# Gate and up of a dense feed-forward with token blocks as weights of the array, and a transpose of the products ahead of down

## The chip, the core and the metric

The kernel runs on one core of a Trainium2 chip. The metric is the device time of one execution in microseconds (us). Times of an execution agree within a few tenths of a per cent as a rule; the time before is the median of three runs. The profile is one execution, and its instructions are attributed to lines of the kernel (L726 is line 726).

## The reference

Two blocks follow each other on x of 256 tokens by 1024 columns, both with two layers, all in float32. The first block is a convolution and pooling mixer with a mixture of 32 experts; the change does not touch it. A layer of the second block is

```python
mod = c_act @ ada_w[l] + ada_b[l]          # nine vectors of 1024: sh1, sc1, g1, ... g3
h = rmsnorm(x, norm_pre[l, 0]) * (1.0 + sc1) + sh1
y = (silu(h @ w_gate[l, 0]) * (h @ w_up[l, 0])) @ w_down[l, 0]      # D_FF = 2816
x = x + 0.5 * g1 * rmsnorm(y, norm_post[l, 0])
...                                         # attention of two kinds
h = rmsnorm(x, norm_pre[l, 2]) * (1.0 + sc3) + sh3
y = (silu(h @ w_gate[l, 1]) * (h @ w_up[l, 1])) @ w_down[l, 1]
x = x + 0.5 * g3 * rmsnorm(y, norm_post[l, 2])
```

So there are four dense feed-forward stages: the first and second are the two of layer 0, the third and fourth those of layer 1. The modulation vectors of a layer come from a weight of 1024 x 9216.

## The kernel before

**Units and pieces.** A feed-forward stage runs over 11 units of 256 hidden columns. A unit's weights (gate, up: 1024 x 256 each; down: 256 x 1024) land in one of four slots of a ring in SBUF, 3 MB by three DMAs from the Sync engine's queue. A slot is filled anew once its user has released it. A unit is worked off in six pieces of 128 x 1024 values: four for gate and up (each holds two of the eight blocks of 128 rows, for both matrices), two for down (128 hidden rows each).

**Products in three terms.** TensorE multiplies in a rounded 4-byte format (fp32r). For float32's precision each factor is split in a high part (the value rounded to fp32r) and a low part (the value less its high part), and three products are added: high x high, high x low, low x high. For each weight piece ScalarE writes the high part (`high`, L1562) and VectorE the low part (`low`, L2051), into one of three slots of `wsp`. A slot is free when TensorE has used the piece that was there three pieces before (semaphore `wused`). The tokens' parts lie in `hsp`, turned, with 128 of the 1024 columns on the partitions and 256 tokens along the free axis.

**Gate and up (`gate_up`, L730).** Per piece and block k, for two halves c of the unit's 256 hidden columns and for gate and up (g), `thrice` (L722 to 728) issues three matmuls: a 128x128 block of weights is loaded in the array and the 256 tokens move. That is 96 matmuls of 256 columns per unit. Bank c of PSUM then holds gate (columns 0 to 255) and up (256 to 511) of 128 hidden columns, by tokens. ScalarE takes Silu of the gates (`gate_silu`, L1567), VectorE multiplies with up (`product`, L2060) into `silu`, ScalarE writes the product's high part (`high_act`, L1574) and VectorE its low part (`low_act`, L2065), into `asp`.

**Down (`down`, L745).** With the product by hidden columns on the partitions, blocks of 128 tokens of `asp` are loaded in the array, and 512 columns of the down weights move: 24 matmuls per unit into banks 4 to 7 (L753), in two halves, one per piece.

**Order.** Each engine works through its own list in order, written out by hand. TensorE: gate and up of units 0 and 1, down of unit 0, then eight times (`four`, two rounds of four): gate and up of unit j + 2, down of unit j + 1, and the modulation's sums; then the last gate and up, and down twice. Ahead of the last down it spreads the gate vector (`spread_gate`, L1245). In the loop ScalarE's list per unit is: high parts of pieces 13, 14 and 15 (numbered as in the first round), Silu, high part of piece 16, `high_act`, 17, 18. VectorE's is the same with low parts (13, 14, 15, product, 16, `low_act`, 17, 18).

**The modulation.** In stages one and three VectorE also multiplies one unit of modulation weights (1024 x 768) by the condition vector in each of the eight loop iterations: eight operations over 128 x 768 (`ada_unit`, L2009 and L2012), two before the low part of piece 13, three before 14, three before 15. TensorE adds them over the partitions with 12 small matmuls (`ada_sum`, L712) at the end of the iteration, and VectorE adds the bias (`ada_mod`, L2021) after the low part of piece 18. Stage two does three such units for the next layer, in its iterations 0, 3 and 6. Stage four does none.

Of the kernel before, what the change touches and what calls it, by code (L numbers as in the profile page):

```python
# [17 lines left out]
F32 = mybir.dt.float32  # L18
F32R = mybir.dt.float32r
ALU = mybir.AluOpType  # L20
# [3 lines left out]
P = 128  # L24
T = 256
# [116 lines left out]
SECOND = ("vec_t ada_acc ada_sum ada_mod ada_part hn h hl whi wlo wused sil act prod ph yq ysq sd px xsd dx xT "  # L142
# [11 lines left out]
def build(nc, a, out, scratch):  # L154
    with ExitStack() as ctx:
# [533 lines left out]
        def _(pe):  # L689
# [40 lines left out]
            def gate_up(at, count, ready=None, bank=0):  # L730


                for q in range(4):
                    pe.wait_ge(S.wlo, count + q + 1)
                    for k in (2 * q, 2 * q + 1):
                        if ready is not None:
                            pe.wait_ge(S.hl, ready + k + 1)
                        for c in range(2):
                            for g in range(2):
                                last = thrice(ps[:, bank + c, g * T:(g + 1) * T], (at + q) % SPLITS, q,  # L740
                                              lambda w: w[:, g, k % 2, c * P:(c + 1) * P],
                                              hsp[:, 0, k, :], hsp[:, 1, k, :],
                                              start=(k == 0 and g == 0), stop=(k == KD - 1))
                    last.then_inc(S.wused, 1)

# [502 lines left out]
            for l in range(L):  # L1248
                A = attention[l]
                for f in range(2):  # L1250
# [16 lines left out]
                    up(4, pb + 4, bank=2)  # L1267
                    dn(0, 8, pb + 8, base + 1, first=True)

                    def four(i):  # L1270
                        for j in range(4):
                            pe.wait_ge(S.prod, i * 4 + base + j + 2)
                            up(10 + 6 * j, i * 24 + pb + 10 + 6 * j)
                            dn(1 + j, 14 + 6 * j, i * 24 + pb + 14 + 6 * j, i * 4 + base + j + 2)
                            if f == 0:

                                pe.wait_ge(S.ada_mod, i * 4 + j + units_in(2) + MODS * l)
                                ada_sum(i * 4 + j + 12 * l, j % 2, 3)
                            elif more and 4 * i + j in AHEAD_AT:
                                u = AHEAD_AT[4 * i + j]  # L1280
                                ada_sum(9 + u, (9 + u) % 2, 3, u * AC)
# [6 lines left out]
                    pe.wait_ge(S.prod, base + 10)  # L1288
                    up(58, pb + 58)
                    dn(9, 62, pb + 62, base + 10)  # L1290
                    pe.wait_ge(S.prod, base + 11)
                    spread_gate(gate, 0)
                    if more:
                        pe.wait_ge(rows_in, 16 * (L * ROW_LOADS + (l + 2) * ROW_LOADS_2))
                        vectors(second, NR_2, NR_3, 2, n=2)
# [222 lines left out]
        def _(eng):  # L1518
# [50 lines left out]
            def high_act(slot, count, pieces=None):  # L1569

                eng.wait_ge(S.prod, count)
                if pieces is not None:
                    eng.wait_ge(S.wused, pieces)
                act_(asp[:, slot, 0], silu[:, slot, :, :], ACT.Identity).then_inc(S.ph, 1)  # L1574
# [204 lines left out]
            for l in range(L):  # L1779
                A = attention[l]  # L1780
                for f in range(2):
# [30 lines left out]
                    high_act(base % 2, base + 1)  # L1812
# [4 lines left out]
                    hi(10, 2, 0)  # L1817
                    high_act((base + 1) % 2, base + 2)
                    hi(11, 2, 1)
                    hi(12, 2, 2)  # L1820

                    def four(i):
                        for j in range(4):
                            e = 4 * i + j if f else j
                            hi(13 + 6 * j, 2 + e, 3, i)
                            hi(14 + 6 * j, 1 + e, 4, i)
                            hi(15 + 6 * j, 1 + e, 5, i)
                            gate_silu((base + j) % 2, i * 24 + pb + 14 + 6 * j)
                            hi(16 + 6 * j, 3 + e, 0, i)
                            high_act((base + j) % 2, i * 4 + base + 3 + j, i * 24 + pb + 10 + 6 * j)  # L1830
                            hi(17 + 6 * j, 3 + e, 1, i)
                            hi(18 + 6 * j, 3 + e, 2, i)
# [10 lines left out]
                    hi(64, 10, 4)  # L1843
                    high_act((base + 10) % 2, base + 11, pb + 58)
                    hi(65, 10, 5)
# [146 lines left out]
        def _(eng):  # L1992
# [70 lines left out]
            def low_act(slot, count):  # L2063
                eng.wait_ge(S.ph, count)
                v_.tensor_tensor(asp[:, slot, 1], silu[:, slot, :, :], asp[:, slot, 0].bitcast(F32), ALU.subtract  # L2065
                                 ).then_inc(S.act, 1)
# [418 lines left out]
            for l in range(L):  # L2485
# [4 lines left out]
                for f in range(2):  # L2490
# [58 lines left out]
                    low_act(base % 2, base + 1)  # L2549
# [5 lines left out]
                    low_act((base + 1) % 2, base + 2)  # L2555
                    lo(11, 2, 1)
                    if f:
                        gate_spread(64, 0.5, 112)
                    lo(12, 2, 2)

                    def four(i):
                        for j in range(4):
# [14 lines left out]
                            lo(16 + 6 * j, 3 + e, 0, i)  # L2577
                            low_act((base + j) % 2, i * 4 + base + 3 + j)
                            lo(17 + 6 * j, 3 + e, 1, i)
# [16 lines left out]
                    lo(64, 10, 4)  # L2596
                    low_act((base + 10) % 2, base + 11)
                    lo(65, 10, 5)
# [310 lines left out]
```

## Time and profile before

| what | value |
|---|---|
| runs | 2092.07, 2092.76, 2099.22 us; median 2092.76 |
| profiled execution | 2098.92 us, span 2097.2 us, granted clock 0.971 over all |
| busy share of the span | TensorE 95%, weight loads 77%, VectorE 62%, ScalarE 35%, GpSimd 3% |
| moved by DMA | 547 MB, 261 GB/s over the span |
| feed-forward stages | 1021 to 1230, 1352 to 1558, 1561 to 1771, 1895 to 2085 us |

Times in the rows are from the span's start. PE is TensorE's matmuls, PEld its weight loads (they overlap matmuls), DVE VectorE, ACT ScalarE, SP the Sync engine. A matmul's duration covers its way through the array; the next one starts long before its end, so costs are read from starts. What stands behind an arrow is what ended an engine's idle time.

### The profile page before, as it was taken

The numbers are of one execution on the slowest core, as the hardware profiler recorded it, in microseconds if no ns is written. First come the engines' busy times: TensorE is split into PE (matmuls) and PEld (weight loads), VectorE is DVE, ScalarE is ACT, GpSimd is POOL, SyncE is SP. The second block draws the span as 40 slices with busy tenths as digits, with TensorE's granted clock in tenths as the row PEclk, the third lists the DMA queues.
The fourth block names the chain that finished last, engine by engine and source line by source line (L and its number), as shares of the span: only waits on it lengthen the run. The fifth ranks groups of instructions, "written<-read, shape, count | busy, mean of one in ns | idle before, by whom it ended". The sixth has DMA issues, their size and how long they took to land.

```text
span 2097.2 us, 30480 instructions
## 1 busy us (share of the span) xinstructions
PE 1996.5 (95%) x12003; PEld 1621.1 (77%) x12003; DVE 1291.3 (62%) x2022; ACT 726.6 (35%) x1230; POOL 70.4 (3%) x111
## 2 busy tenths in 40 slices
PE   4989899999899899999899999999999999999998
PEld 3878755554788755555799988899989998988997
DVE  6889323333899513333688865776657887576455
ACT  2021212221202212221543465544464335555444
POOL 0201000000021000000000002100000000110000
PEclk7999799999999899999999999999999999999999
DMA  8938789996959779998689963467665997515651
GB/s 313 374 101 312 310 349 370 368 362 259 319 176 335 315 293 370 367 371 309 232 308 330 329 161 96 139 230 273 236 215 202 335 332 214 141 61 181 221 181 41
DMA packets 266961, 547.03 MB, mean 261 GB/s; under 512 B 31042, under 2 KB 187212, under 8 KB 242252
## 3 DMA queue, kind: packets, MB, share of 16 engines
q1 hardware_dynamic: 266828, 545.19, 72.7%
q8 instruction: 91, 1.49, 0.3%
q14 instruction: 42, 0.34, 0.1%
HBM read 544.08 MB, written 4.22 MB: 261 GB/s over the span
## 4 chain that ended last, share of the span: by engine, by line
PE 69%; DVE 19%; issue 4%; ACT 3%; SPq 3%; DMA 2%; POOL 0%; DVEq 0%; POOLq 0%; ACTq 0%
PE ps L829 11%; PE ps L753 9%; DVE arena L2130 6%; PE ps L781 6%; DVE acc L2012 6%; PE ps L726 6%; PE ps L728 6%; PE ps L727 6%; PE ps L914 5%; PE ps L695 5%; DVE wsp L2051 2%; SPq L430 2%; PE ps L898 1%; PE ps L712 1%; ACT wsp L1562 1%
## 5 line engine op out<-in xcount | busy, mean ns | idle before, releaser
L2051 DVE TENSOR_TENSOR wsp<-ring,wsp 128x1024 fp32r<-128x1024 f32 x264 | 321.8, 1224 | 185.6 <-ACT wsp L1562 178.5
L726 PE MATMUL ps<-hsp,wsp 128*128 128x256 f32 x1408 | 402.0, 285 | 5.3 <-DVE hsp L2528 3.1
L727 PE MATMUL ps<-hsp,wsp 128*128 128x256 f32 x1408 | 399.3, 284 | 0.0
L728 PE MATMUL ps<-hsp,wsp 128*128 128x256 f32 x1408 | 399.3, 284 | 0.0
L1562 ACT ACTIVATE wsp<-ring 128x1024 fp32r<-128x1024 f32 x264 | 278.1, 1057 | 334.7 <-PE ps L728 245.1
L695 PE MATMUL ps<-arena,ring 128*128 128x256 f32 x1280 | 285.2, 384 | 4.5 <-PE ps L695 2.8
L726 PEld LDWEIGHTS ps<-hsp,wsp 128*128 128x128 f32 x1408 | 270.6, 192 | 8.3 <-DVE wsp L2051 3.9
L695 PEld LDWEIGHTS ps<-arena,ring 128*128 128x128 f32 x1280 | 245.2, 193 | 39.7 <-issue 5.0
L727 PEld LDWEIGHTS ps<-hsp,wsp 128*128 128x128 f32 x1408 | 270.7, 192 | 0.7
L728 PEld LDWEIGHTS ps<-hsp,wsp 128*128 128x128 f32 x1408 | 270.7, 192 | 0.0
L753 PE MATMUL ps<-wsp,asp 128*128 128x512 f32 x1056 | 254.9, 394 | 1.7 <-DVE wsp L2051 0.2
L829 PE MATMUL ps<-ring,hpick 128*64 128x512 f32 x1024 | 232.9, 609 | 6.3 <-issue 6.3
L753 PEld LDWEIGHTS ps<-wsp,asp 128*128 128x128 f32 x1056 | 194.4, 188 | 49.0 <-DVE wsp L2051 9.7
L2012 DVE SCALAR_TENSOR_TENSOR acc<-ring,cvec,acc 128x768 f32<-128x768 f32 x217 | 221.0, 1018 | 11.2 <-DVE wsp L2051 3.6
L829 PEld LDWEIGHTS ps<-ring,hpick 128*64 128x64 f32 x1024 | 75.4, 141 | 156.4 <-issue 156.4
L2324 DVE SCALAR_TENSOR_TENSOR x<-ps,mod,x 128x256 f32<-128x256 f32 x256 | 106.6, 478 | 96.7 <-PE ps L899 95.4
L2387 DVE TENSOR_REDUCE rt<-ps 64x1 f32<-64x2 f32 x64 | 10.1, 157 | 210.4 <-PE ps L856 209.3
L2130 DVE SCALAR_TENSOR_TENSOR arena<-arena,vec 128x256 f32<-128x256 f32 x240 | 129.2, 538 | 8.6
L914 PE MATMUL ps<-ring,turned_e 128*64 128x512 f32 x512 | 119.2, 608 | 0.0
L781 PE MATMUL ps<-epick,hth 128*128 128x256 f32 x256 | 84.0, 424 | 4.2 <-ACT hpick L1633 2.7
L1619 ACT ACTIVATE silu_e<-ps 128x256 f32<-128x256 f32 x32 | 12.3, 383 | 218.0 <-PE ps L829 218.0
L2378 DVE TENSOR_TENSOR y_low<-ps,y_high 128x512 fp32r<-128x512 f32 x64 | 44.3, 692 | 68.6 <-ACT y_high L1612 68.6
(254 smaller groups left out, 2576.3 us busy)
## 6 DMA issues: line engine op xcount, KB each, us to landing
ring<-in_w_expert_gate_dram SPq DMA_DIRECT2D x64, 1024.0 KB, 8.7
ring<-in_w_expert_up_dram SPq DMA_DIRECT2D x64, 1024.0 KB, 10.8
ring<-in_w_expert_down_dram SPq DMA_DIRECT2D x64, 1024.0 KB, 7.8
ring<-in_ada_w_dram SPq DMA_DIRECT2D x48, 1152.0 KB, 9.3
ring<-in_ffn_w_gate_dram SPq DMA_DIRECT2D x44, 1024.0 KB, 11.8
ring<-in_ffn_w_up_dram SPq DMA_DIRECT2D x44, 1024.0 KB, 13.7
ring<-in_ffn_w_down_dram SPq DMA_DIRECT2D x44, 1024.0 KB, 5.2
ring<-in_w_ada_dram SPq DMA_DIRECT2D x32, 1152.0 KB, 11.2
```

Source lines behind the costliest of these rows:

```text
L695: last = mm(dst, wk(k), rhs(k), start=(k == 0), stop=(k == n - 1))
L726: mm(dst, hi, v_hi, start=start, stop=False, skip_group_check=True)
L727: mm(dst, hi, v_lo, start=False, stop=False, skip_group_check=True)
L728: return mm(dst, lo, v_hi, start=False, stop=stop, skip_group_check=True)
L753: last = mm(yps(hf, dh), tok, w[:, wide_cols(dh)], start=start, stop=(final and c == 1 and tok is t_lo), skip_group_check=True)
L781: last = mm(dst, src, epick[:, half % 2, hf, :], start=(part == 0 and hf == 0 and k % 2 == 0), stop=(part == 1 and hf == TH - 1), skip_gro ...
L829: last = mm(ps[halves(t), i % 2, :], hpick[:, m % 2, k, i % 2 * P + CAP * t:i % 2 * P + CAP * (t + 1)], w3(unit)[:, 0:2, k, :], start=(k = ...
L914: last = mm(ps[halves(t), 4 + dh, :], turned_e[:, i % 2, c, halves(t)], wdown(unit)[:, c, wide_cols(dh)], start=(c == 0), stop=(c == 1))
L1562: act_(split_part(at % SPLITS, 0, n), piece(unit, n), ACT.Identity).then_inc(S.whi, 1)
L2012: last = v_.scalar_tensor_tensor(acc[:, slot, :], w[:, k, :], cond[:, k:k + 1], acc[:, slot, :], ALU.mult, ALU.add)
L2051: v_.tensor_tensor(split_part(at % SPLITS, 1, n), piece(unit, n), split_part(at % SPLITS, 0, n, F32), ALU.subtract).then_inc(S.wlo, 1)
L2130: last = v_.scalar_tensor_tensor(cv[:, c, :], vpad[:, c, j:j + T], vB[:, j * KC + c:j * KC + c + 1], cv[:, c, :], ALU.mult, ALU.add)
```

## The change

Gate and up now load blocks of 128 tokens (`hsp`) in the array and let 512 weight columns move, 256 of gate and 256 of up, into one bank per half of the tokens: 48 matmuls per unit. The Silu and the product keep their shapes, but the product now has tokens on the partitions. So a new step of TensorE, `turn_unit`, waits for the product and transposes its four 128x128 blocks into a free bank (bank 2, for unit 0 bank 0). `high_act` waits for that (semaphore `turn`) and reads the bank, and so does `low_act`. On TensorE `turn_unit` of a unit stands where the wait for the product was, ahead of the next gate and up; for unit 0 it stands in the middle of unit 1's gate and up. On ScalarE and VectorE `high_act` and `low_act` move by one piece, from behind piece 16 to behind piece 17 (and likewise at a stage's start and end).

```diff
@@ -139,7 +139,7 @@
          "upad pooled yb_t yb ya_t ya mix o_t xm").split()
 EXPERTS = ("log_t log lexp ht_t hth htl sel rank route gsel gath_t gath gathl cs_t cs_m cs upd dnd sil act at_t at "
            "selt_t selt yh yl sc_t xs xd wrank wsel wgt_t wgt wgath_t wgath wcs yg").split()
-SECOND = ("vec_t ada_acc ada_sum ada_mod ada_part hn h hl whi wlo wused sil act prod ph yq ysq sd px xsd dx xT "
+SECOND = ("vec_t ada_acc ada_sum ada_mod ada_part hn h hl whi wlo wused sil act prod turn ph yq ysq sd px xsd dx xT "
           "dg rep gr").split()
 ATTENTION = "mm qk vv S sc nm e p T pt pv y inv h hn hl whi wlo wused yl sqv ssum gsd oev yc".split()
 
@@ -727,7 +727,7 @@
                 mm(dst, hi, v_lo, start=False, stop=False, skip_group_check=True)
                 return mm(dst, lo, v_hi, start=False, stop=stop, skip_group_check=True)
 
-            def gate_up(at, count, ready=None, bank=0):
+            def gate_up(at, count, ready=None, bank=0, between=None):
 
 
                 for q in range(4):
@@ -735,13 +735,25 @@
                     for k in (2 * q, 2 * q + 1):
                         if ready is not None:
                             pe.wait_ge(S.hl, ready + k + 1)
-                        for c in range(2):
-                            for g in range(2):
-                                last = thrice(ps[:, bank + c, g * T:(g + 1) * T], (at + q) % SPLITS, q,
-                                              lambda w: w[:, g, k % 2, c * P:(c + 1) * P],
-                                              hsp[:, 0, k, :], hsp[:, 1, k, :],
-                                              start=(k == 0 and g == 0), stop=(k == KD - 1))
+                        hi, lo = (split_part((at + q) % SPLITS, part, q)[:, :, k % 2, :] for part in range(2))
+                        for hf in range(TH):
+                            t_hi, t_lo = (hsp[:, part, k, hf * P:(hf + 1) * P] for part in range(2))
+                            dst = ps[:, bank + hf, :]
+                            mm(dst, t_hi, hi, start=(k == 0), stop=False, skip_group_check=True)
+                            mm(dst, t_hi, lo, start=False, stop=False, skip_group_check=True)
+                            last = mm(dst, t_lo, hi, start=False, stop=(k == KD - 1), skip_group_check=True)
                     last.then_inc(S.wused, 1)
+                    if q == 1 and between is not None:
+                        between()
+
+            def turn_unit(slot, count, bank):
+
+                pe.wait_ge(S.prod, count)
+                for c in range(2):
+                    for hf in range(TH):
+                        last = pe.transpose(ps[:, bank, c * T + hf * P:c * T + (hf + 1) * P],
+                                            silu[:, slot, hf, c * P:(c + 1) * P], ident[:])
+                last.then_inc(S.turn, 1)
 
             def down(at, count, slot, first, final):
 
@@ -1264,12 +1276,12 @@
                         pe.wait_ge(S.prod, base)
                     up = gate_up
                     up(0, pb, KD * F)
-                    up(4, pb + 4, bank=2)
+                    up(4, pb + 4, bank=2, between=lambda: turn_unit(base % 2, base + 1, 0))
                     dn(0, 8, pb + 8, base + 1, first=True)
 
                     def four(i):
                         for j in range(4):
-                            pe.wait_ge(S.prod, i * 4 + base + j + 2)
+                            turn_unit((base + j + 1) % 2, i * 4 + base + j + 2, 2)
                             up(10 + 6 * j, i * 24 + pb + 10 + 6 * j)
                             dn(1 + j, 14 + 6 * j, i * 24 + pb + 14 + 6 * j, i * 4 + base + j + 2)
                             if f == 0:
@@ -1285,12 +1297,13 @@
                     else:
                         with pe.Fori(0, 2) as i:
                             four(i)
-                    pe.wait_ge(S.prod, base + 10)
+                    turn_unit((base + 9) % 2, base + 10, 2)
                     up(58, pb + 58)
                     dn(9, 62, pb + 62, base + 10)
-                    pe.wait_ge(S.prod, base + 11)
+                    turn_unit((base + 10) % 2, base + 11, 2)
                     spread_gate(gate, 0)
                     if more:
+                        pe.wait_ge(S.act, base + 11)
                         pe.wait_ge(rows_in, 16 * (L * ROW_LOADS + (l + 2) * ROW_LOADS_2))
                         vectors(second, NR_2, NR_3, 2, n=2)
                     dn(10, 64, pb + 64, base + 11, final=True)
@@ -1566,12 +1579,12 @@
                 eng.wait_ge(S.wused, count)
                 act_(silu[:, slot, :, :], ps[:, bank:bank + 2, 0:T], ACT.Silu).then_inc(S.sil, 1)
 
-            def high_act(slot, count, pieces=None):
-
-                eng.wait_ge(S.prod, count)
+            def high_act(slot, count, pieces=None, bank=2):
+
+                eng.wait_ge(S.turn, count)
                 if pieces is not None:
                     eng.wait_ge(S.wused, pieces)
-                act_(asp[:, slot, 0], silu[:, slot, :, :], ACT.Identity).then_inc(S.ph, 1)
+                act_(asp[:, slot, 0], ps[:, bank, :].rearrange("p (c t) -> p c t", c=2), ACT.Identity).then_inc(S.ph, 1)
 
             def windows():
                 for w in range(WINDOWS_MAX):
@@ -1809,14 +1822,14 @@
                     hi(5, 1, 1)
                     gate_silu(base % 2, pb + 4)
                     hi(6, 1, 2)
-                    high_act(base % 2, base + 1)
+                    high_act(base % 2, base + 1, bank=0)
                     hi(7, 1, 3)
                     hi(8, 0, 4)
                     hi(9, 0, 5)
                     gate_silu((base + 1) % 2, pb + 8, bank=2)
                     hi(10, 2, 0)
+                    hi(11, 2, 1)
                     high_act((base + 1) % 2, base + 2)
-                    hi(11, 2, 1)
                     hi(12, 2, 2)
 
                     def four(i):
@@ -1827,8 +1840,8 @@
                             hi(15 + 6 * j, 1 + e, 5, i)
                             gate_silu((base + j) % 2, i * 24 + pb + 14 + 6 * j)
                             hi(16 + 6 * j, 3 + e, 0, i)
+                            hi(17 + 6 * j, 3 + e, 1, i)
                             high_act((base + j) % 2, i * 4 + base + 3 + j, i * 24 + pb + 10 + 6 * j)
-                            hi(17 + 6 * j, 3 + e, 1, i)
                             hi(18 + 6 * j, 3 + e, 2, i)
                     if f:
                         four(0)
@@ -1841,8 +1854,8 @@
                     hi(63, 9, 5)
                     gate_silu((base + 10) % 2, pb + 62)
                     hi(64, 10, 4)
+                    hi(65, 10, 5)
                     high_act((base + 10) % 2, base + 11, pb + 58)
-                    hi(65, 10, 5)
                     table(ACT.Sqrt)
                     keep_gate(gate, 0)
                     both(root_down(j0 + 1))
@@ -2060,10 +2073,10 @@
                 v_.tensor_tensor(silu[:, slot, :, :], silu[:, slot, :, :], ps[:, bank:bank + 2, T:2 * T], ALU.mult
                                  ).then_inc(S.prod, 1)
 
-            def low_act(slot, count):
+            def low_act(slot, count, bank=2):
                 eng.wait_ge(S.ph, count)
-                v_.tensor_tensor(asp[:, slot, 1], silu[:, slot, :, :], asp[:, slot, 0].bitcast(F32), ALU.subtract
-                                 ).then_inc(S.act, 1)
+                v_.tensor_tensor(asp[:, slot, 1], ps[:, bank, :].rearrange("p (c t) -> p c t", c=2),
+                                 asp[:, slot, 0].bitcast(F32), ALU.subtract).then_inc(S.act, 1)
 
             def copy_vectors(V, n_a, n_b, bank, n=1):
                 eng.wait_ge(V.vec_t, n)
@@ -2546,16 +2559,16 @@
                     lo(5, 1, 1)
                     gate_and_up(0)
                     lo(6, 1, 2)
-                    low_act(base % 2, base + 1)
+                    low_act(base % 2, base + 1, 0)
                     lo(7, 1, 3)
                     lo(8, 0, 4)
                     lo(9, 0, 5)
                     gate_and_up(1)
                     lo(10, 2, 0)
-                    low_act((base + 1) % 2, base + 2)
                     lo(11, 2, 1)
                     if f:
                         gate_spread(64, 0.5, 112)
+                    low_act((base + 1) % 2, base + 2)
                     lo(12, 2, 2)
 
                     def four(i):
@@ -2575,8 +2588,8 @@
                             lo(15 + 6 * j, 1 + e, 5, i)
                             gate_and_up(2 + j, i * 4)
                             lo(16 + 6 * j, 3 + e, 0, i)
+                            lo(17 + 6 * j, 3 + e, 1, i)
                             low_act((base + j) % 2, i * 4 + base + 3 + j)
-                            lo(17 + 6 * j, 3 + e, 1, i)
                             lo(18 + 6 * j, 3 + e, 2, i)
                             if f == 0:
                                 mod2(i * 4 + AHEAD + j)
@@ -2594,8 +2607,8 @@
                     lo(63, 9, 5)
                     gate_and_up(10)
                     lo(64, 10, 4)
+                    lo(65, 10, 5)
                     low_act((base + 10) % 2, base + 11)
-                    lo(65, 10, 5)
                     if more:
                         keep_ahead(12, 3)
                         copy_vectors(second, NR_2, NR_3, 2, n=2)
```

## Rows read from the trace of the kernel before

**Rows 1.** The page, chain of work that ended last, shares by engine

```profile
PE 69%; DVE 19%; issue 4%; ACT 3%; SPq 3%; DMA 2%; POOL 0%; DVEq 0%; POOLq 0%; ACTq 0%
```

**Rows 2.** Windows: length; busy PE, PEld, DVE, ACT, POOL; clock; DMA; GB/s

```profile
1181.77:1200.49 18.72, 18.63 (x133) 17.30 (x133) 16.02 (x17) 7.37 (x8) 0.00 (x0) 1.00 0.95 336
1948.52:1965.50 16.98, 16.98 (x122) 16.03 (x121) 8.65 (x8) 7.37 (x8) 0.00 (x0) 1.00 0.69 223
...
1021.00:1230.00 209.00, 206.56 (x1451) 191.06 (x1451) 167.02 (x187) 91.01 (x116) 0.00 (x0) 1.00 0.86 291
```

**Rows 3.** The chain in order of time (start, length, what), stages two, four

```profile
1549.75 1.72 PE ps L1245 x4
...
1926.23 5.47 PE ps L753 x24
1943.21 5.47 PE ps L753 x24
```

**Rows 4.** Order of time on TensorE, stage four (start, length, instruction)

```profile
1926.07 5.63 PE L753 MATMUL ps<-wsp,asp 128*128 128x512 f32 x24
1931.54 0.28 PE L726 MATMUL ps<-hsp,wsp 128*128 128x256 f32 x1
```

**Rows 5.** The chain in order of time, one unit of stage one

```profile
1163.02 3.06 PE ps L753 x12
1166.07 1.23 PE ps L712 x12
...
1170.33 1.07 ACT wsp L1562
1171.42 1.24 DVE wsp L2051
...
1181.77 1.43 PE ps L753 x5
```

**Rows 6.** Order of time on VectorE, the same unit

```profile
1163.18 0.69 DVE L2060 TENSOR_TENSOR silu<-silu,ps 128x512 f32<-128x512 f32 x1 [0.22 <-DVE wsp L2051]
...
1165.53 0.69 DVE L2065 TENSOR_TENSOR asp<-silu,asp 128x512 fp32r<-128x512 f32 x1
1166.13 2.35 DVE L2051 TENSOR_TENSOR wsp<-ring,wsp 128x1024 fp32r<-128x1024 f32 x2
...
1169.12 1.02 DVE L2012 SCALAR_TENSOR_TENSOR acc<-ring,cvec,acc 128x768 f32<-128x768 f32 x1
1171.42 1.22 DVE L2051 TENSOR_TENSOR wsp<-ring,wsp 128x1024 fp32r<-128x1024 f32 x1 [1.28 <-ACT wsp L1562]
```

**Rows 7.** Order of time on TensorE, transposes of FP32 blocks

```profile
1010.79 0.82 PE L1220 MATMUL ps<-ident,x 128*128 128x128 f32 x6
1012.11 1.31 PE L1220 MATMUL ps<-ident,x 128*128 128x128 f32 x10 [0.50 <-DVE x L2324]
1013.26 2.84 PE L1228 MATMUL ps<-ident,ones 128*128 128x128 f32 x24
```

**Rows 8.** Order of time on ScalarE, the unit of stage one

```profile
1163.29 1.06 ACT L1562 ACTIVATE wsp<-ring 128x1024 fp32r<-128x1024 f32 x1 [2.47 <-DMA ring<-in_ffn_w_up_dram]
1164.26 0.62 ACT L1574 ACTIVATE asp<-silu 128x512 fp32r<-128x512 f32 x1
1164.78 1.05 ACT L1562 ACTIVATE wsp<-ring 128x1024 fp32r<-128x1024 f32 x1
...
1178.97 0.60 ACT L1567 ACTIVATE silu<-ps 128x512 f32<-128x512 f32 x1 [1.82 <-PE ps L728]
```

**Rows 9.** The chain in order of time, down in stage two

```profile
1406.19 3.02 PE ps L753 x12
```

**Rows 10.** Order of time on TensorE, start of stage two

```profile
1355.92 5.47 PE L1236 MATMUL ps<-std,x 128*128 128x128 f32 x32 [2.10 <-DVE std L2449]
...
1368.90 0.39 PE L726 MATMUL ps<-hsp,wsp 128*128 128x256 f32 x1 [0.44 <-DVE wsp L2051]
```

**Rows 11.** Windows: start of stage two

```profile
1350.00:1366.00 16.00, 12.81 (x91) 12.08 (x90) 10.70 (x21) 12.14 (x27) 0.00 (x0) 0.89 0.91 326
```

## Prediction

> **What bounds the kernel now.** I read the page's chain first: TensorE holds 69% of it, VectorE 19% [rows 1]. Shares over 2097 us hide stages, so next come windows over the four feed-forward stages (1021-1230, 1352-1558, 1561-1771 and 1895-2085 us, together 815 us; the change touches nothing else) and over single units [rows 2]. The first stage has TensorE busy for 207 of 209 us and VectorE for 167; one unit there has VectorE at 16.0 of 18.7 us, one of stage four at 8.7 of 17.0, both with TensorE granted its full clock, 1.00 (2.4 GHz).
>
> A stage is eleven units. In stage four the period of a unit is 1943.21 - 1926.23 = 16.98 us on the chain [rows 3], the 24 down matmuls take 1931.54 - 1926.07 = 5.47 us from start to start [rows 4], and what is left, 11.51 us, is 96 gate-and-up matmuls. No wait stands in it: TensorE alone bounds that stage. In stages one and three the period is 1181.77 - 1163.02 = 18.75 us, and the chain [rows 5] passes through three engines: second half of down (3.06), the 12 small sums of the modulation (1.23), the first piece of gate-and-up, then ScalarE's split of piece 13 (1170.33), VectorE's (1171.42), and from there only VectorE until the second half of the next down can start (1181.77). VectorE's order [rows 6] shows why: between the low parts it accumulates a whole unit of modulation weights (8 operations of about 1.0 us). TensorE waits about 0.26 us per unit for it (3.0 for a half that takes 2.74 undisturbed), so here both engines are nearly late, and VectorE's in-order queue sets the end.
>
> **The change part by part.**
>
> *Gate and up.* The 96 matmuls of 256 columns (lines 726 to 728) become 48 of 512 columns. Today's cost is 11.51 / 96 = 0.1199 us each. The 512-column price stands in the down matmuls, which have the same operand type, a 128x128 token block as weights and 512 weight columns moving: 5.47 / 24 = 0.228 us [rows 4]. 48 x 0.228 = 10.94 us, a saving of 0.57 us per unit. Bounds: nothing saved if 512 columns cost twice 0.1199; 0.57 is the other end, since this row is the same shape. I take 0.57.
>
> *Four transposes per unit.* New on TensorE, FP32, 128x128. Ten such transposes stood back to back from 1012.11 until the next work at 1013.26: 0.115 us each [rows 7]. The whole ten took 1.31 us, so the last alone 1.31 - 9 x 0.115 = 0.27. From below, six in 0.82 us less that 0.27, over five gaps: 0.11; from above 0.27, if none overlapped. I take 4 x 0.115 = 0.46 us. So a unit bound by TensorE gains 0.57 - 0.46 = 0.11 us. The Trainium skill, "TensorE: Matmul & The Clock Gate", "Part 4: PE-mode transpose", prices a transpose at about 275 ns within a kernel: that is this trace's duration of one (270), while the pitch is 115, and by the section's figure four would take 1.1 us (the third rival works the same case from rows).
>
> *Where the turned product is split.* ScalarE's high part and VectorE's low part (lines 1574, 2065) now read PSUM after the transposes. VectorE's product (line 2060) reads 512 PSUM columns in 0.69 us, as long as the low part from SBUF alone [rows 6], and ScalarE's Silu takes 0.60 from PSUM against 0.62 from SBUF [rows 8]: I cost the source at nothing, bounds -0.02 to +0.02.
>
> *The new wait, stages one and three.* Before, high part and low part of the product ran right after the product, under the first half of down: ScalarE at 1164.26, VectorE at 1165.53, long before anything needed them. Now they wait for the transposes, which TensorE issues only after the second half of down and the 12 sums. Behind ScalarE's waiting high part stands the split of piece 18; behind VectorE's low part stand the low part of piece 18, the modulation result, the next unit's first two modulation operations and then piece 13, the one that starts VectorE's long stretch.
> Count from the start of the second half of down (1163.02). The sums end and gate-and-up starts at 4.15 (1167.17). The last transpose now starts at 4.15 + 3 x 0.115 = 4.50 and reaches ScalarE 0.32 later (0.28 drain, 0.04 reaction): 4.82. High part: the next ScalarE instruction starts 0.52 after it (1164.26 to 1164.78): 5.34. Split of piece 18, and VectorE 1.09 behind (1170.33 to 1171.42): 6.43. From the start of that low part to the end of the second modulation operation VectorE takes 2.87 today (1167.27, half of the pair at 1166.13, to 1170.14): 9.30. Only then comes piece 13, which starts at 8.40 today. It is 0.90 us later, the 10.35 us from there to the next second half (1171.42 to 1181.77) do not shrink, so the period grows by 0.90 us. The idle 1.28 us that VectorE has before piece 13 today is what is used up.
> Bounds: TensorE's own path to piece 13 becomes 4.15 + 0.46 + 12 x 0.228 + 0.28 + 1.09 = 8.72, so at least +0.32 even if the splits cost nothing; with transposes at 0.27 it is +1.37. What is saved in gate-and-up after its first piece buys nothing here: TensorE meets the second half at 4.15 + 0.46 + 10.94 + 2.74 = 18.29 and waits till 19.65, 1.3 us per unit. The weight DMA keeps step: ScalarE's wait for the landed unit [rows 8] recurs with the period, since its slot is freed by piece 13's low part.
> Eight iterations per stage: 8 x 0.90 = 7.2.
>
> *Stage two* has three units with modulation ahead of time; the same stretch decides there (second half of down 3.02 instead of 2.74 [rows 9]), without the sums before it. Order as above without them and without the modulation result: 0.85 later. 3 x 0.85 = 2.55, and five other loop units at -0.11 = -0.55.
>
> *Start of a stage.* Units 0 and 1 would gain 2 x 0.57 - 0.46 = 0.68. Piece 2 still starts when its low part is there (1368.90 [rows 10]), which takes the gain of the first two pieces, and ScalarE now holds piece 7 behind the transposes in the middle of unit 1 (they start at about 1379.8; high part 1380.5, piece 7 split 1381.0, low 1382.1 to 1383.4; TensorE there at 1383.0): 0.4 us of waiting. About 0.3 gained is left.
> *End of a stage.* One gate-and-up less 0.57, two turns 0.92: +0.35. The last split (0.32 + 0.52 + 0.7 = 1.6 us behind the last transpose) hides under the gate's spreading matmuls (1.72 us [rows 3]); without that cover 1.6 us per stage would be added.
>
> **Sum.** Stages one and three: 7.2 - 0.3 + 0.35 = 7.25 each, 14.5. Stage two: 2.55 - 0.55 - 0.3 + 0.35 = 2.05. Stage four: 8 x -0.11 - 0.3 + 0.35 = -0.83. Together +15.7 us. The profiled execution took 2098.92 (span 2097.2 and 1.7 around it), so 2114.6 in its terms. It lies 6.2 above the median of the runs, 2092.76, at the slow end of 2092.07 to 2099.22; on the median the forecast is 2108.5 us, 0.75% slower.
>
> **The rivals.**
> 1. *VectorE's slack swallows the wait* (not slower). Place: piece 13 in stages one and three. For it: VectorE is busy only 16.0 of 18.7 us per unit [rows 2]. Then TensorE alone sets the end: 0.26 us of waiting goes and 0.11 is gained, -0.37 x 19 units = -7.0, with five units of stage two and stage four (-1.4): -8.4, 2084.4 us. It decides if piece 13's low part starts by 8.0 us after the second half of down, 0.4 earlier than now; against it, TensorE's path alone makes it 8.72.
> 2. *Only TensorE's path counts*, because the high and low parts find room: +0.32 x 19 = 6.1, less 1.4 as above and about zero for starts and ends: +4.9, 2097.7 us. Against it: the order in which both engines hold them is written in the code.
> 3. *Transposes cost their duration.* 0.47 us more before the last start in 19 units, 0.63 more in the other 25: 8.9 + 15.8 = +24.7 on the forecast, 2133 us. Against it stand the ten at 0.115. By the Trainium skill's section cited above this case has the same size.
> 4. *The new wait lowers the clock.* Granted is 1.00 in the units now [rows 2]; in 1350-1366, which has a 2.1 us wait, it is 0.89 [rows 10, 11]. Were that so in the 16 loop units of stages one and three, 0.11 x 16 us each, +28: 2137 us. Against it: the new wait is 1.3 us.
>
> **How the numbers follow.** Forecast 0.72, with its own range 2102 to 2115 (0.6 to 1.1 us per loop unit, and the runs' own spread); rival 1 0.07, rival 2 0.11, rival 3 0.05, rival 4 0.05. About 0.5% (10.5 us) can be told from no change: slower begins at 2103.2, faster below 2082.3. Slower: nearly all of the forecast, rivals 3 and 4, 0.79. Same: rival 2, most of rival 1, a corner of the forecast, 0.17. Faster 0.04. The range takes in rival 2's bound below and, above, the forecast on the profiled execution's level with 1.37 us per unit in part: 2097 to 2122.
>
> **What would show it.** Gate-and-up matmuls 0.228 us apart, 48 per unit; four transposes about 0.115 apart. Stage four's period at 16.87. In stages one and three a period near 19.65, ScalarE's high part released by a transpose, VectorE idle 1.5 us ahead of the low part and none before piece 13, TensorE waiting over 1 us in the middle of down. It is wrong if that period is below 19.0 or above 20.2, or if stage four moves by more than 3 us.

## The result and the profile after

The changed kernel takes 2114.86 us against 2096.93 us before (medians of six runs each), a ratio of 1.0091, 95% interval 1.0072 to 1.0109. A control, run later beside the kernel before, gave 1.0084 (1.0067 to 1.0101). It is slower, by 14 to 23 us; the forecast was +15.7 us.

The profiled execution took 2118.37 us, span 2116.6, 19.4 above the span before. Not all of that is the change. The transposes of x that open the second block started at 1010.8 us before and at 1014.7 us after, and in a second profile of the same changed kernel (span 2103.1) at 1002.7 us, with no changed instruction ahead of them. From there to the end it is 1086.4 us before, 1101.9 and 1100.4 us after: +15.5 and +14.0. The table splits it by the chain, from down of unit 0 to down of unit 9 in each stage (nine periods):

| stage | before | after | difference | forecast for the same part |
|---|---|---|---|---|
| one | 167.21 | 172.89 | +5.7 | +7.1 |
| two | 157.83 | 158.96 | +1.1 | +1.9 |
| three | 166.76 | 172.99 | +6.2 | +7.1 |
| four | 152.82 | 151.24 | -1.6 | -1.0 |

The second profile of the changed kernel gives 172.96, 158.96, 173.01 and 151.24. Together these loops are 11.5 us longer in both profiles, where +15.1 was forecast; the rest of the +15.5 and +14.0 lies outside the loops and is taken up in the last section.

Stage four first, the part that TensorE alone bounds. The chain (start, length, what), against [rows 3]:

```profile
1946.82 5.44 PE ps L765 x24
1963.63 5.44 PE ps L765 x24
```

The period is 16.81 us, before 16.98. In order of time on TensorE, against [rows 4]:

```profile
1952.10 0.60 PE L754 MATMUL ps<-ident,silu 128*128 128x128 f32 x4
1952.46 0.48 PE L742 MATMUL ps<-wsp,hsp 128*128 128x512 f32 x1
...
1963.47 0.84 PE L765 MATMUL ps<-wsp,asp 128*128 128x512 f32 x3
```

Four transposes start the next work 0.36 us later, and 48 matmuls of 512 columns fill the 11.01 us to the next down.

Now a unit of stage one. The chain, against [rows 5]:

```profile
1171.28 3.01 PE ps L765 x12
1174.29 1.23 PE ps L712 x12
1175.52 0.51 PE ps L754 x4
...
1176.55 1.06 ACT wsp L1575
...
1189.50 1.24 DVE wsp L2064
...
1190.78 0.50 PE ps L765
```

The period is 1190.78 - 1171.28 = 19.50 us. Gate-and-up is no longer on the chain: from the sums it goes to the transposes, to ScalarE's list and then to VectorE. VectorE in order of time, against [rows 6] (in brackets the idle time ahead of an instruction and what ended it):

```profile
1172.04 2.35 DVE L2064 TENSOR_TENSOR wsp<-ring,wsp 128x1024 fp32r<-128x1024 f32 x2
1176.68 0.69 DVE L2078 TENSOR_TENSOR asp<-ps,asp 128x512 fp32r<-128x512 f32 x1 [2.29 <-ACT asp L1587]
1177.63 1.23 DVE L2064 TENSOR_TENSOR wsp<-ring,wsp 128x1024 fp32r<-128x1024 f32 x1 [0.25 <-ACT wsp L1575]
1178.77 0.16 DVE L2034 TENSOR_TENSOR mod<-ps,vec 128x6 f32 x1
...
1179.49 1.02 DVE L2025 SCALAR_TENSOR_TENSOR acc<-ring,cvec,acc 128x768 f32<-128x768 f32 x1
1180.43 1.22 DVE L2064 TENSOR_TENSOR wsp<-ring,wsp 128x1024 fp32r<-128x1024 f32 x1
```

The 1.28 us that VectorE stood idle ahead of piece 13 (now 1180.43) are gone; 2.29 us of idle time stand ahead of the product's low part instead. ScalarE shows what it waits for, against [rows 8], and TensorE where it pays:

```profile
1176.05 0.60 ACT L1587 ACTIVATE asp<-ps 128x512 fp32r<-128x512 f32 x1 [3.46 <-PE ps L754]
```

```profile
1171.28 3.01 PE L765 MATMUL ps<-wsp,asp 128*128 128x512 f32 x12 [1.18 <-DVE wsp L2064]
1174.13 1.39 PE L712 MATMUL ps<-ones,acc 128*128 128x1 f32 x12
1175.38 0.64 PE L754 MATMUL ps<-ident,silu 128*128 128x128 f32 x4
```

TensorE stands 1.18 us in the middle of this down, and about as long in that of each other unit with modulation work. Over the run the idle time ahead of down matmuls is 20.8 us, where it was 1.7 us.

### The profile page after: what moved, and what is told of

Read it like the earlier page. It is cut to its first block, busy times and chain, and to the rows that moved or that the text cites. A ratio compares the mean times of both kernels' runs of the same rounds, so it can differ in the third digit from the quotient of the medians.

```text
span 2116.6 us, 26585 instructions
## 1 busy us (share of the span) xinstructions
PE 1992.2 (94%) x10067; PEld 1527.6 (72%) x10067; DVE 1292.2 (61%) x2022; ACT 724.6 (34%) x1230; POOL 70.4 (3%) x111
## 4 chain that ended last, share of the span: by engine, by line
PE 64%; DVE 22%; issue 6%; ACT 4%; SPq 2%; DMA 1%; POOL 0%; DVEq 0%; ACTq 0%; POOLq 0%
PE ps L841 11%; PE ps L765 9%; DVE acc L2025 7%; DVE arena L2143 6%; PE ps L793 6%; PE ps L695 6%; PE ps L926 5%; PE ps L742 4%; PE ps L744 4%; PE ps L743 4%; DVE wsp L2064 3%; ACT wsp L1575 2%; PE ps L712 2%; PE ps L910 1%; SPq L430 1%
## 5 line engine op out<-in xcount | busy, mean ns | idle before, releaser
L742 PE MATMUL ps<-wsp,hsp 128*128 128x512 f32 x704 | 279.7, 397 | 6.6 <-DVE hsp L2541 3.1
L744 PE MATMUL ps<-wsp,hsp 128*128 128x512 f32 x704 | 274.7, 390 | 0.0
L743 PE MATMUL ps<-wsp,hsp 128*128 128x512 f32 x704 | 274.2, 389 | 0.0
L765 PE MATMUL ps<-wsp,asp 128*128 128x512 f32 x1056 | 253.0, 392 | 20.8 <-DVE wsp L2064 20.8
L742 PEld LDWEIGHTS ps<-wsp,hsp 128*128 128x128 f32 x704 | 132.2, 188 | 38.0 <-DVE wsp L2064 8.6
L744 PEld LDWEIGHTS ps<-wsp,hsp 128*128 128x128 f32 x704 | 132.1, 188 | 28.4
L743 PEld LDWEIGHTS ps<-wsp,hsp 128*128 128x128 f32 x704 | 132.4, 188 | 26.0
## 6 DMA issues: line engine op xcount, KB each, us to landing
ring<-in_ffn_w_up_dram SPq DMA_DIRECT2D x44, 1024.0 KB, 13.9
```

Of the source, the lines that this page charges most:

```text
L742: mm(dst, t_hi, hi, start=(k == 0), stop=False, skip_group_check=True)
L743: mm(dst, t_hi, lo, start=False, stop=False, skip_group_check=True)
L744: last = mm(dst, t_lo, hi, start=False, stop=(k == KD - 1), skip_group_check=True)
L765: last = mm(yps(hf, dh), tok, w[:, wide_cols(dh)], start=start, stop=(final and c == 1 and tok is t_lo), skip_group_check=True)
```

## The experiments

All ratios are to the kernel before, run beside it on the same chip, with 95% intervals. "The four loops" are the sum of the table above: 644.6 us before, 656.1 in the changed kernel. Two theories stood against each other. The queue theory: in stages one and three the end is set by the in-order lists of ScalarE and VectorE, which now hold piece 18, the modulation and piece 13 behind the transposes. The occupancy theory: the four transposes and the reads from PSUM cost by themselves, wherever they stand.

**Gate and up alone.**

```diff
 def turn_unit(slot, count, bank):
     pe.wait_ge(S.prod, count)
-    (four transposes, S.turn)
 def high_act(slot, count, pieces=None, bank=2):
-    eng.wait_ge(S.turn, count)
+    eng.wait_ge(S.prod, count)
-    act_(asp[:, slot, 0], ps[:, bank, :]...
+    act_(asp[:, slot, 0], silu[:, slot, :, :]...
```

> The gate-and-up half of the change alone: the changed kernel without the transposes; the splits read the product from SBUF as soon as it is there. It leaves out that the product is turned, so down multiplies the wrong way round. Queue theory: nothing waits any more behind the sums, TensorE's path to piece 13 is 2.85 + 1.25 + 2.73 + 1.39 = 8.22, period of stages one and three 18.57 (before 18.72), stage four 5.44 + 10.93 = 16.37 (before 16.98): 0.6 us in each of 28 units and 0.15 in 16, about 18 to 19 us less than before, ratio 0.991. If 512 columns cost the same per column as 256, stage four stays at 16.98 and the ratio is 1.000.

Ratio 0.9915 (0.9896 to 0.9933), median 2075.66 us. The chain, two units each of stages one and four (down is L760 there):

```profile
1151.64 3.01 PE ps L760 x12
1170.26 3.06 PE ps L760 x12
...
1938.74 5.44 PE ps L760 x24
1955.06 5.44 PE ps L760 x24
```

Periods 18.62 and 16.32, where 18.57 and 16.37 were expected. So the wider matmuls pay: 48 of them take 16.32 - 5.44 = 10.88 us, 0.227 each, against 11.51 for 96. The transposes in place cost 16.81 - 16.32 = 0.49 us per unit, most of these 0.63 us: 0.36 is their own, and 0.13 is lost in the 48 matmuls behind them (11.01 us instead of 10.88).

**Transposes ahead of the sums.**

```diff
 up(10 + 6 * j, ...)
 dn(1 + j, ...)
+turn_unit((base + j + 2) % 2, i * 4 + base + j + 3, 2)
 if f == 0:
     ada_sum(...)
-turn_unit(...)          # was at the start of the next iteration
```

> The changed kernel with the four transposes of a unit issued right behind its predecessor's down, ahead of the 12 modulation sums instead of behind them. Queue theory (stages one and three are set by VectorE's and ScalarE's in-order lists, which stand behind the transposes): the high part of the product starts 1.25 us earlier, piece 13's low part is then late by TensorE's path only (8.66 us after the second half of down instead of 9.15), period 19.0 instead of 19.50, 16 units, about 8 us less than the changed kernel: near 2107, still slower than before. Occupancy theory (the transposes' own TensorE time and the new PSUM reads cost, wherever they stand): the same 12 sums and four transposes lie between down and gate-and-up, so period 19.50 and about 2115 as in the changed kernel.

Ratio 1.0051 (1.0035 to 1.0068). The chain has

```profile
1159.95 3.03 PE ps L765 x12
1178.98 3.02 PE ps L765 x12
```

a period of 19.03 us, 0.47 less than the changed kernel's, with the same instructions on every engine. Occupancy can't explain that; the place in the order does. The four loops are 6.4 us shorter than the changed kernel's (about 8 expected).

**The splits behind piece 18.**

```diff
 hi(17 + 6 * j, 3 + e, 1, i)
-high_act(...)
 hi(18 + 6 * j, 3 + e, 2, i)
+high_act(...)
 ...
 lo(17 + 6 * j, 3 + e, 1, i)
-low_act(...)
 lo(18 + 6 * j, 3 + e, 2, i)
 if f == 0:
     mod2(i * 4 + AHEAD + j)
+low_act(...)
```

> The changed kernel with the product's high part behind piece 18 on ScalarE and its low part behind piece 18 and the modulation result on VectorE. Queue theory: piece 18 no longer waits for the transposes, piece 13 is late by TensorE's path alone (8.66), period 19.0, and 0.4 us less in the three modulation units of stage two: about 9 us less than the changed kernel, near 2106. Occupancy theory: no change, period 19.50, about 2115.

Ratio 1.0031 (1.0013 to 1.0049). The chain, and VectorE's start of piece 13:

```profile
1177.41 3.01 PE ps L765 x12
1196.40 3.02 PE ps L765 x12
```

```profile
1182.82 0.69 DVE L2078 TENSOR_TENSOR asp<-ps,asp 128x512 fp32r<-128x512 f32 x1
...
1186.04 1.23 DVE L2064 TENSOR_TENSOR wsp<-ring,wsp 128x1024 fp32r<-128x1024 f32 x1 [0.95 <-ACT wsp L1575]
```

The period is 18.99 us. The low part follows at once on VectorE, and ahead of piece 13 VectorE waits for ScalarE's part again, that is for TensorE's path, 8.63 us after the second half of down (expected 8.66). The four loops are 8.6 us shorter than the changed kernel's (about 9 expected). The medians of this run and the one before lie 6 us apart, of which the loops give 2.2; the rest was not traced.

**Only VectorE's low part behind piece 18**, ScalarE's list as in the changed kernel (the second half of the last diff).

> The changed kernel with only VectorE's low part of the product moved behind piece 18 and the modulation result; ScalarE's list stays. Queue theory: piece 18's high part is as late as before (ScalarE's list holds it), so VectorE idles until 6.35 us and then has the low part (0.65 us) between the modulation result and the next modulation operations, in the stretch that decides: piece 13 at 9.8, period 20.1, 0.6 us more per unit: about 10 us slower than the changed kernel, near 2125. Occupancy theory: no change, about 2115.

Ratio 1.0137 (1.0112 to 1.0162), the slowest of all.

```profile
1163.17 3.01 PE ps L765 x12
1183.27 3.02 PE ps L765 x12
```

```profile
1169.53 1.23 DVE L2064 TENSOR_TENSOR wsp<-ring,wsp 128x1024 fp32r<-128x1024 f32 x1 [3.23 <-ACT wsp L1575]
...
1170.74 0.68 DVE L2078 TENSOR_TENSOR asp<-ps,asp 128x512 fp32r<-128x512 f32 x1
...
1172.92 1.22 DVE L2064 TENSOR_TENSOR wsp<-ring,wsp 128x1024 fp32r<-128x1024 f32 x1
```

The period is 20.10 us. Piece 18 is held in ScalarE's list as before (VectorE idles 3.23 us for it), and the low part, which stood in that idle time, now stands in the stretch that decides: +0.60 us per unit. The four loops are 11.5 us longer than the changed kernel's (about 10 expected). Here a move within one engine's order that looks harmless costs that much, because the other engine's list isn't moved with it.

**The sums in the wait.** TensorE's 12 small matmuls (six calls in the code, each with two records in the trace) go where it stands idle, between the halves of down.

```diff
 def down(at, count, slot, first, final, between=None):
 ...
         last.then_inc(S.wused, 1)
+        if c == 0 and between is not None:
+            between()          # the modulation's ada_sum
```

> The changed kernel with the 12 modulation sums moved between the two halves of down, where TensorE waits 1.1 us per unit for VectorE. Queue theory: transposes, splits and piece 13 all come 1.25 us earlier (7.9 us after the second half of down), period 18.25, close to TensorE's own sum of 18.2; 16 x 1.25 = 20 us, and about 3 in stage two: near 2092, about 5 us below the kernel before. Occupancy theory: TensorE has the same work, but the wait in down is filled: period 19.50 - 1.1 = 18.4 at best. If the weight DMA becomes the bound (share 0.94 at 18.7 us), the period stops near 18.7: about 2100.

Ratio 0.9969 (0.9956 to 0.9982): faster than before, by 0.3%. The four loops are 20.8 us shorter than the changed kernel's (about 23 expected).

```profile
1176.04 1.23 PE ps L712 x12
1177.28 2.90 PE ps L765 x12
1180.17 0.44 PE ps L754 x4
...
1710.31 2.72 PE ps L765 x12
...
1728.64 2.72 PE ps L765 x12
```

The period is 18.33 us in the unit shown and 18.2 to 18.3 in the others of stage three's second half (18.25 expected), and TensorE's instructions follow on one another. In two earlier units the weight DMA shows on the chain, as the third case of the expectation had it:

```profile
1605.85 17.11 DMA ring<-in_ffn_w_up_dram
```

Those two take 19.39 and 19.04 us. Stage three from down of unit 0 to down of unit 9 takes 164.66 us; one plain period of 16.8 and eight of 18.2 are 162.4. So the DMA takes about 2 us of that stage, not the whole gain.

**The same move in the kernel before.**

> The kernel before with only the 12 modulation sums moved between the two halves of down. Queue theory: TensorE's path to piece 13 is 2.89 + 2.88 + 1.39 = 7.16, VectorE's own 7.1, so VectorE's bound is 17.5 and TensorE's own work of 5.47 + 11.51 + 1.25 + 0.15 = 18.38 sets the period (18.72 before): 0.34 x 16, and 0.26 in three units, 5 to 6 us less than before, ratio 0.997. Then nearly all that the changed kernel gained from this move beyond the kernel before is the move's, not the wider matmuls'. If the wait in down were not where the sums fit, the ratio is 1.000.

Ratio 0.9978 (0.9966 to 0.9991). The edit is that of the last diff, in the kernel before; the chain:

```profile
1710.31 2.75 PE ps L753 x12
...
1728.69 2.75 PE ps L753 x12
```

18.38 us, the sum that was expected to the hundredth. The move alone takes 4.8 us off the four loops of the kernel before. The changed kernel with its sums moved has loops another 4.6 us shorter, by the wider matmuls less the transposes (0.17 us per unit in stage four), but its longer stage ends (last section) take 2.7 us of that back. So most of what it gains over the kernel before is the move's, and the ratios' intervals, 0.9956 to 0.9982 and 0.9966 to 0.9991, overlap.

**Both moves**, the sums in the wait and the splits behind piece 18.

> The changed kernel with both moves: the sums between the halves of down, and the product's splits behind piece 18 on ScalarE and VectorE. Queue theory: piece 13 at about 7.75 (VectorE) or 7.41 (TensorE), bound 18.1, below TensorE's own 18.2, so period 18.2 and TensorE dense in all four stages; 1 to 2 us below the kernel with the sums moved alone, ratio to before 0.996. If the splits behind piece 18 land in VectorE's long stretch instead, period above 18.3 and no gain over the sums alone.

Ratio 0.9966 (0.9953 to 0.9978), period 18.22 us:

```profile
1712.16 2.72 PE ps L765 x12
...
1730.38 2.72 PE ps L765 x12
```

TensorE's own sum. Against the sums alone, where 1 to 2 us less were expected, the four loops are 0.8 us shorter and the times show no difference.

**All moves**, with the first product's splits behind piece 7 at a stage's start (`high_act` behind `hi(7, ...)`, `low_act` behind `lo(7, ...)`).

> The changed kernel with the sums between the halves of down, the splits behind piece 18, and at a stage's start the first product's splits behind piece 7 instead of ahead of it. Queue theory: TensorE's wait of about 0.2 to 0.4 us ahead of piece 7 in the second unit goes, in four stages about 1 us: 0.0005 below the kernel with the two moves (0.9966), which the times can hardly tell; the trace shows pieces 6 and 7 back to back. If that wait had another cause, it stays.

Ratio 0.9965 (0.9952 to 0.9978), median 2085.47 us against 2092.42: the ratio as low as any with all four transposes, 0.35% below the kernel before. Pieces 6 and 7 of the second unit in stage two, with both moves and then with all:

```profile
1378.53 0.39 PE L742 MATMUL ps<-wsp,hsp 128*128 128x512 f32 x1
1379.52 0.50 PE L742 MATMUL ps<-wsp,hsp 128*128 128x512 f32 x1
```

```profile
1374.82 0.39 PE L742 MATMUL ps<-wsp,hsp 128*128 128x512 f32 x1
1375.50 0.39 PE L742 MATMUL ps<-wsp,hsp 128*128 128x512 f32 x1
```

The step from the last group of piece 6 to the first of piece 7 falls from 0.99 to 0.68 us, the plain step. The wait was the one that the prediction named: from there to the next down it is 0.45 us less (3.39 instead of 3.84), where 0.4 was forecast.

**The control.**

> The changed kernel itself, as a control beside the next one. Its stages' loops and ends are 13 us longer than before in the profiles, its median 18. If the loops are all of it, the ratio is near 1.0063 and the rest was the run-to-run spread of the stretches that the change doesn't touch; if something outside the stages is slower too, the ratio stays at 1.009 and the first 1018 us are longer again.

1.0084, on the side of the second case. But its first stretch was 12 us shorter than in the first profile, not longer, and its loops were the same to 0.1 us. The first stretch varies by itself, and the +14.0 behind it agrees with the low end of the control's interval. The 1 to 4 us between the profiles' part (+14.0, +15.5) and the medians (+16.5, +17.9) were not traced further.

## Why the prediction was right

The time forecast, 2108.5 us, rested on +15.7 us; measured were +17.9 us in the medians (+16.5 in the control), and +14.0 and +15.5 us in the part of the profiles that the change can touch. Of the 6.4 us between the forecast and the measured 2114.86, 4.2 are the base: the kernel before took 2092.76 in the three runs of the forecast and 2096.93 in six. The mechanism came out as forecast, the wait through the two lists first of all. That the sum came out so close is in part luck: the loops gave 11.5 us instead of 15.1, and the starts and ends of the stages 2.4 instead of 0.6.

*Gate and up* were priced from down's matmuls at 0.228 us each; they took 0.227. *The transposes* were priced at 0.46 us per unit; in place they took 0.49. The third rival, by duration (0.27 each), fell: the four of a unit take 0.60 us with the last one's way through the array, (0.60 - 0.27) / 3 = 0.11 apart. "Part 4: PE-mode transpose" of "TensorE: Matmul & The Clock Gate" in the Trainium skill gives about 275 ns for a transpose in one kernel's context. The trace agrees for the time that a single one lasts (272 ns, the median), but not for its cost in a row, 0.11 us. *The splits' new source* cost nothing, as forecast: 0.60 and 0.69 us from PSUM. Stage four's gain came out as 0.17 us per unit instead of 0.11, since down itself takes 5.44 us instead of 5.47 and gate-and-up 10.88 instead of 10.94.

*The new wait* is where nearly all of the time went, by the steps named. From the start of the second half of down: transposes' end reaches ScalarE at 4.77 us (forecast 4.82), piece 18's high part starts at 5.27 (5.34), its low part at 6.35 (6.43), piece 13 at 9.15 (9.30), the next second half at 19.50 (19.65). The term was over-sized: 0.75 to 0.80 us per unit instead of 0.90, and the shortfall sits in four places: 0.05 us up to ScalarE's start, 0.02 and 0.01 at the two handovers, 0.07 in VectorE's stretch ahead of piece 13. Eight periods make 6.2 us in place of 7.2. In stage two's three units it is 0.73 instead of 0.85. VectorE's idle time ahead of the low part is 2.29 us, where 1.5 was forecast; it ends with the high part in either case.

*The first rival*, VectorE's slack swallows the wait, was wrong in the changed kernel for the reason given (TensorE's path alone makes piece 13 late) and right about where the slack was: with the sums taken off that path and the splits behind piece 18, TensorE alone sets 18.2 us. *The second rival*, only TensorE's path, is what the two single moves produce: 19.03 and 18.99, against 19.04 worked out with it. Neither is what the changed kernel does. *The fourth*, a lower clock through the new wait, did not occur in the loops: the granted clock is 1.00 from 1053 to 1226 us with the 1.18 us waits in it. At the ends of stages one and three, where the forecast had no new wait, a lower clock stands behind one in half of the profiles' places (last section).

*Stage starts* gained nothing (24.13 us from the first gate-and-up matmul to the first down, before and after), where 0.3 was forecast. The forecast says that the first two pieces' gain is lost, but its 0.68 less 0.4 leaves that gain in: half of 0.57, which is the 0.3. *Stage ends* came as forecast in stages two and four: one of the two turns, 0.46 us, falls behind the last period of the table, and +0.4 was measured there. In stages one and three they are +1.3 us: the cover that was to hide the last split did not hold, and the two lists cost time there too. The forecast also lacked the spread of stretches outside the stages, some 12 us between executions of one program. It is as large as the effect, and only the split by stages shows which of the forecast's terms held.

## What to carry to other kernels

A step that moves from "early, under cover" to "just in time" is priced at what stands behind it in each in-order list, not at its own length: here 0.5 us of transposes, under a saving of 0.6, cost 0.8 us per unit through two lists. Ask first what the lists of the other engines do while they wait for the moved step, and move both engines' entries together; moving VectorE's alone made it worse. Ask the same at the end of a stage, where other work stands in the lists. Where TensorE stands idle for another engine, put its small independent work there: that took 20.8 us off the loops of the changed kernel and 4.8 off those of the kernel before.

## What the runs showed that was not expected

The first 1000 us, which no experiment changed and which all share, ended between 1002.7 and 1014.7 us in the profiles.

The ends of stages one and three, which the forecast had covered by the gate's spreading matmuls, are on the chain now. Before, it went along TensorE to the end of the last down. Now it goes from the last transposes through the high and the low part to VectorE, which has five modulation operations (`acc`) and the stage's normalisation behind the low part. The end of stage three:

```profile
1780.22 0.45 PE ps L754 x4
...
1780.70 0.61 ACT asp L1587
...
1781.94 0.62 DVE acc L2022
...
1792.38 0.30 DVE std L2462
```

From down of unit 9 to the 32 matmuls of 128 columns that open the attention it takes 18.2 us in both stages, where it took 16.9. These matmuls, before and after:

```profile
1773.69 3.81 PE L1236 MATMUL ps<-std,x 128*128 128x128 f32 x32 [1.01 <-DVE std L2449]
```

```profile
1792.81 5.44 PE L1248 MATMUL ps<-std,x 128*128 128x128 f32 x32 [1.96 <-DVE std L2462]
```

The granted clock over them is 1.00 before and 0.69 after, so a part of them ran at the lower of the clock's two levels, 1.2 GHz. In the eight profiles of kernels with the transposes this wait is 1.93 to 1.97 us at both places, and eight of the 16 places show the low clock and 5.44 us. In the three profiles without transposes the wait is 1.01 to 1.05 us, and none of the six places shows it. So the change seems to cost 1.6 us more at each of these two places, in some executions and not in others; no run tried this wait by itself. The same matmuls at the start of stages one, two and four, behind waits of 2.1 to 2.6 us that the change leaves alone, show the low clock in 17 of 33 places, with and without the change.

With this the two profiles add up. The loops give 11.5 us and the four ends 3.4, and about 1.0 is taken back within the attention, nearly all after stage one (why was not traced). The first profile has one more place with the low clock than the profile before, 1.6 us, which makes +15.5; the second has as many, which makes 13.9 of its +14.0.
